# Down projection of a two-layer decoder trunk: tokens stationary, weights moving by 512 columns, sums turned back at the end

## The chip, the core and the metric

The kernel runs as one program on one core of a Trainium2 chip. The metric is device time in microseconds (us) of one execution; lower is better. TensorE (PE in the profile) multiplies a stationary tile of up to 128 x 128 by a moving tile of up to 512 columns and adds into PSUM, which has 8 banks of 512 fp32 columns per partition here. VectorE (DVE) and ScalarE (ACT) read PSUM and prepare operands, SyncE (SP) and GpSimd (POOL) issue DMAs.

## What is computed

Two layers over 576 tokens at once (512 prompt tokens and 64 of a second group). Each layer has a token mixer, then the MLP that this change is about, then a gated embedding. Cut to what matters:

```
D_MODEL = 1024
D_FF = 4 * D_MODEL

def rms_norm(x, w):
    y = x32 * lax.rsqrt(jnp.mean(x32 * x32, axis=-1, keepdims=True) + EPS)
    return (y * w.astype(jnp.float32)).astype(x.dtype)

    u = jnp.square(jax.nn.relu(rms_norm(h, norm_pre_mlp) @ w_up))
    h = h + rms_norm(u @ w_down, norm_post_mlp)
    h = h + jax.nn.sigmoid(h @ w_ple_gate) * (p_i @ w_ple)
```

## The kernel before, in words

Activations lie features by tokens: 128 features on the partitions, the T = 576 tokens on the columns, KT = 8 such tiles for the 1024 model features, FT = 32 for the hidden ones. Every product is made of three in a reduced format: both operands are split into a leading part (`_hi_part`, a copy by ScalarE) and a remainder (`_lo_part`, a subtraction by VectorE), and hi x hi, hi x lo and lo x hi are added up in PSUM. So each weight unit of 128 x 1024 is loaded (512 KB), split by `split_w(i)` on both engines, and used.

The MLP of a layer is laid out in SLOTS = 16 slots. Slot s makes two up tiles: plainly for the first FAST = 3 slots, later from NP = 7 half-size products (`product`, lines 2202 to 2217: 12 matmuls of 288 columns each, 84 in all) into PSUM banks 0, 1, 5, 2, 3, 4, 6, which VectorE adds up. From slot 2 on a slot also carries two units of the down projection, listed by `beside(s)`; what is left stands in `ENDING`. The hidden tiles are taken in CHUNKS = 8 chunks of KD = 4.

Down projection (`down_half`, `down_whole`, lines 2219 to 2237): the weights are stationary, 128 x 128, and the hidden tile moves by HALF = 288 tokens. A unit gives two output tiles `n`, each 4 hidden tiles x 2 halves x 3 parts = 24 matmuls, so 48 per unit, and there are 32 units a layer. The sums are features by tokens, as everything else. After each chunk VectorE adds the 576 columns of a tile into `y` (`add_down`, line 2657).

At the end of the MLP the last chunk is ordered so that work overlaps. Five output tiles are finished whole (`WHOLE`), the last LAST = 3 by halves of the tokens (`HALVES`): first half 0 of all three, then half 1. While TensorE works on half 1, VectorE and ScalarE square and add up half 0 (`square_half`, `accumulate_half`), a matmul with ones sums it over the features (L2297), ScalarE makes 1/rms (`rstd_half`), and VectorE norms, adds to `h` and splits `h` for the first three gate tiles (lines 2793 to 2808), which TensorE takes by halves too (L2269 to 2271, `half_product`). The fourth gate tile begins at L2106.

Who waits is set by semaphores: `side_mm` and `side_ev` count down sums made and read, `half_mm` and `half_ev` the same for the halves, `sq_down` and `acc_down` the squares and their sums, `w_split`, `u_split` and `x_split` the operands that are split, `c_ev` the reads of up products. Each engine's order is the program's.

Of the kernel before, what the change touches and what calls it, by code (L numbers as in the profile page):

```python
# [16 lines left out]
P = 128  # L17
# [52 lines left out]
KD = 4  # L70
# [6 lines left out]
def beside(s):  # L77

    if s < 2:
        return []  # L80
    c, half = divmod(s - 2, 2)
    return [(c, 2 * half)] if s == SLOTS - 1 else [(c, 2 * half), (c, 2 * half + 1)]


ENDING = [(CHUNKS - 1, 0), (CHUNKS - 1, 1), (CHUNKS - 1, 2), (CHUNKS - 2, 3), (CHUNKS - 1, 3)]
# [10 lines left out]
for s in range(SLOTS):  # L96
# [31 lines left out]

LAST = 3
BESIDE = [[(c, 2 * q + e) for c, q in beside(s) for e in range(2)] for s in range(SLOTS)]  # L130
WHOLE = [(CHUNKS - 1, n) for n in range(KT - LAST)]
HALVES = [(CHUNKS - 1, n) for n in range(KT - LAST, KT)]
SIDE = [f"ple{n}" for n in range(KT)] + [f"down{c}{n}" for s in BESIDE for c, n in s] \
    + [f"down{c}{n}" for c, n in WHOLE + HALVES]
D = {name: i for i, name in enumerate(SIDE)}


def chunk_before(c, n):

    return max(b for b in range(c) if f"down{b}{n}" in D)  # L140
# [137 lines left out]
def build(nc, x_t, consts, params, w_first, p_t, s0_in, w_units, ck, cv,  # L278
          y_out, kp_out, kn_out, vp_out, vn_out, ck_out, cv_out, sp_out, ss_out):
    with ExitStack() as ctx:  # L280
# [111 lines left out]
        def used_up(r):  # L392
# [11 lines left out]
            if r < R_GATE:  # L404
                kind, j = WORK[r - R_UP]
                if kind == "up":
                    return (lin_mm, Q[f"up{j}"] + 1) if j < PLAIN else (prod_mm, NP * (j // 2 - FAST) + 2)
                n = 2 * j + 1
                return side_mm, D[f"down{kind}{n}" if (kind, n) not in ((CHUNKS - 2, KT - 1),) else f"down{CHUNKS - 1}{n}"] + 1
# [161 lines left out]
        for layer in range(DEPTH):  # L571
# [1402 lines left out]
            uh_sb, ul_sb = later("u_hi_part", 9216, KT * T), later("u_lo_part", 13824, KT * T)  # L1974
# [4 lines left out]
            XH, XL, UH, UL, Y = (tiles(v) for v in (xh_sb, xl_sb, uh_sb, ul_sb, y_sb))  # L1979
# [64 lines left out]
            def _(sp):  # L2044
# [11 lines left out]
                def store_last(k):  # L2056
                    sp.wait_ge(*at(h_saved[k % 2], 16 * (k // 2)))
                    for half, done in enumerate(((half_ev, LAST + 1), (z_used, KT))):
# [36 lines left out]
            def _(pe):  # L2095
# [106 lines left out]
                def product(s, m):  # L2202
# [4 lines left out]
                    c, n = (BESIDE[s - 1] + [None] * 4)[b_ // 2]  # L2207
                    pe.wait_ge(*at(side_ev, D[f"down{c}{n}"] + 1))
# [10 lines left out]
                def down_half(out, c, n, half, first=True, last=True):  # L2219

                    i = SPLIT.index(R_OF[c, n // 2])
                    pe.wait_ge(*at(w_split, i + 1))
                    wh, wl, t = w_half(wh_sb, i, n % 2), w_half(wl_sb, i, n % 2), slice(half * HALF, (half + 1) * HALF)
                    for k in range(KD):
                        cols, u = slice(k * P, (k + 1) * P), hidden(KD * c + k)
                        nc.tensor.matmul(out, wh[:, cols], UH[:, u, t], start=first and k == 0, stop=False)  # L2226
                        nc.tensor.matmul(out, wh[:, cols], UL[:, u, t], start=False, stop=False)  # L2227
                        mm = nc.tensor.matmul(out, wl[:, cols], UH[:, u, t], start=False, stop=last and k == KD - 1)  # L2228
                    return mm

                def down_whole(ps, c, n):

                    if n == 0:
                        pe.wait_ge(*at(u_split, KD * (c + 1)))
                    for half in range(2):
                        mm = down_half(ps[:, half, 0:HALF], c, n, half)
                    mm.then_inc(*up(side_mm, 1))

                for s in range(SLOTS):
# [7 lines left out]
                    for j, (c, n) in enumerate(BESIDE[s]):  # L2247
                        if s < FAST:
                            pe.wait_ge(*at(*((lin_ev, Q[f"up{2 * s + j}"] + 1) if j < 2 else (mlp_read, 1))))
                        else:  # L2250
                            p = s - FAST
# [760 lines left out]
```

## Time and profile before

| | us |
|---|---|
| median of 3 runs | 1696.4 |
| lowest to highest | 1695.23 to 1700.74 |
| the profiled execution | 1698.36 |
| span of its profile | 1696.6 |
| PE busy in the span | 1652.0 |
| DVE busy | 1101.8 |
| ACT busy | 692.4 |
| mean granted PE clock | 0.992 |

The profile shows one execution. Busy time of PE counts each matmul from its start to a modelled end, and matmuls overlap, so the time that a stream of them costs is the distance from start to start, not the mean duration; both views are among the rows below. A line number is one of the kernel before; for DVE and ACT a line can be that of a helper (`remainder` is L2554, `leading` L2335).

### The profile page before, as it was taken

The numbers are of one execution on the slowest core, as the hardware profiler recorded it, in microseconds if no ns is written. First come the engines' busy times: TensorE is split into PE (matmuls) and PEld (weight loads), VectorE is DVE, ScalarE is ACT, GpSimd is POOL, SyncE is SP. The second block draws the span as 40 slices with busy tenths as digits, with TensorE's granted clock in tenths as the row PEclk, the third lists the DMA queues.
The fourth block names the chain that finished last, engine by engine and source line by source line (L and its number), as shares of the span: only waits on it lengthen the run. The fifth ranks groups of instructions, "written<-read, shape, count | busy, mean of one in ns | idle before, by whom it ended". The sixth has DMA issues, their size and how long they took to land.

```text
span 1696.6 us, 36345 instructions
## 1 busy us (share of the span) xinstructions
PE 1652.0 (97%) x15770; PEld 1532.6 (90%) x15770; DVE 1101.8 (65%) x1771; ACT 692.4 (41%) x1038; POOL 65.1 (4%) x100
## 2 busy tenths in 40 slices
PE   9999998999999999999999998989999999999999
PEld 8888885699999999999998888756999999999998
DVE  6614876536877777777646257765378777777774
ACT  5422426445433333334543323365364333333342
POOL 0002000100000000000000120001000000000000
PEclk9999999999999999999999998999999999999999
DMA  8421558744936745542482133687449356555411
GB/s 328 161 69 48 200 201 349 304 155 155 339 117 215 248 145 206 205 149 85 159 274 87 63 101 129 238 332 288 151 171 339 122 199 243 179 196 185 166 64 69
DMA packets 62814, 315.27 MB, mean 186 GB/s; under 512 B 7360, under 2 KB 10304, under 8 KB 60352
## 3 DMA queue, kind: packets, MB, share of 16 engines
q1 hardware_dynamic: 54944, 207.76, 34.6%
q0 software_dynamic: 7424, 100.47, 16.8%
q10 hardware_dynamic: 288, 4.72, 0.7%
q8 instruction: 125, 2.05, 0.5%
q14 instruction: 33, 0.27, 0.0%
HBM read 297.59 MB, written 115.80 MB: 244 GB/s over the span
## 4 chain that ended last, share of the span: by engine, by line
PE 90%; DVE 5%; ACT 2%; issue 2%; DMA 1%; SPq 0%; DVEq 0%; ACTq 0%
PE pair L2226 7%; PE pair L2228 7%; PE pair L2227 7%; PE pair L2214 6%; PE pair L2216 6%; PE pair L2215 6%; PE pair L977 3%; PE pair L979 3%; PE pair L981 3%; PE pair L1134 2%; PE pair L894 2%; PE pair L896 2%; PE pair L895 2%; PE pair L2188 2%; PE pair L959 2%
## 5 line engine op out<-in xcount | busy, mean ns | idle before, releaser
L2226 PE MATMUL pair<-u_hi_part,w_hi_part 128*128 128x288 f32 x1024 | 302.6, 296 | 1.5 <-DVE y L2657 1.5
L2228 PE MATMUL pair<-u_hi_part,w_lo_part 128*128 128x288 f32 x1024 | 302.3, 295 | 0.0
L2227 PE MATMUL pair<-u_lo_part,w_hi_part 128*128 128x288 f32 x1024 | 301.9, 295 | 0.0
L2554 DVE TENSOR_TENSOR w_lo_part<-raw,w_hi_part 128x1024 fp32r<-128x1024 f32 (+1 forms) x150 | 169.3, 1131 | 83.5 <-ACT w_hi_part L2335 79.9
L2226 PEld LDWEIGHTS pair<-u_hi_part,w_hi_part 128*128 128x128 f32 x1024 | 192.3, 188 | 2.5 <-DVE y L2657 2.4
L2227 PEld LDWEIGHTS pair<-u_lo_part,w_hi_part 128*128 128x128 f32 x1024 | 192.3, 188 | 0.1
L2228 PEld LDWEIGHTS pair<-u_hi_part,w_lo_part 128*128 128x128 f32 x1024 | 192.3, 188 | 0.0
L2335 ACT ACTIVATE w_hi_part<-raw 128x1024 fp32r<-128x1024 f32 (+1 forms) x150 | 144.1, 978 | 87.6 <-PE pair L2216 78.7
L2216 PE MATMUL pair<-x_hi_part,w_lo_part 128*128 128x288 f32 x416 | 122.8, 295 | 0.0
L2215 PE MATMUL pair<-x_lo_part,w_hi_part 128*128 128x288 f32 x416 | 122.6, 295 | 0.0
L2214 PE MATMUL pair<-x_hi_part,w_hi_part 128*128 128x288 f32 x416 | 122.4, 294 | 0.0
L1612 DVE TENSOR_TENSOR win_part<-raw,win_part 128x1024 fp32r<-128x1024 f32 x50 | 61.6, 1234 | 92.5 <-ACT win_part L1377 92.3
L977 PE MATMUL pair<-xn_hi_part,win_part 128*128 128x288 f32 x352 | 113.3, 322 | 2.2 <-issue 2.2
L2686 DVE TENSOR_TENSOR tmp<-tmp,pair 128x288 f32<-128x288 f32 x182 | 82.0, 451 | 49.5 <-PE pair L2216 43.4
L979 PE MATMUL pair<-xn_lo_part,win_part 128*128 128x288 f32 x352 | 107.1, 304 | 0.0
L981 PE MATMUL pair<-xn_hi_part,win_part 128*128 128x288 f32 x352 | 106.8, 303 | 0.0
L1377 ACT ACTIVATE win_part<-raw 128x1024 fp32r<-128x1024 f32 x50 | 52.8, 1055 | 114.4 <-PE pair L961 53.6
L2214 PE MATMUL pair<-t_hi_part,w_hi_part 128*128 128x288 f32 x312 | 92.4, 296 | 0.0
L2215 PE MATMUL pair<-t_lo_part,w_hi_part 128*128 128x288 f32 x312 | 92.2, 296 | 0.0
L2216 PE MATMUL pair<-t_hi_part,w_lo_part 128*128 128x288 f32 x312 | 91.9, 294 | 0.0
L2419 ACT ACTIVATE tmp<-tmp 128x576 f32<-128x576 f32 x64 | 43.9, 687 | 113.8 <-DVE tmp L2691 100.5
L2657 DVE TENSOR_TENSOR y<-y,pair 128x576 f32<-128x576 f32 x102 | 74.4, 748 | 10.5 <-PE pair L2228 10.5
(344 smaller groups left out, 4317.4 us busy)
## 6 DMA issues: line engine op xcount, KB each, us to landing
raw<-w_units SPq DMA_DIRECT2D x210, 512.0 KB, 3.7
ck_out<-ck POOLq DMA_DIRECT2D x16, 3060.0 KB, 15.4
arena<-cv SPq DMA_DIRECT2D x20, 640.0 KB, 6.9
arena<-ck SPq DMA_DIRECT2D x18, 640.0 KB, 8.8
tail<-cv SPq DMA_DIRECT2D x18, 640.0 KB, 11.8
more<-ck SPq DMA_DIRECT2D x12, 640.0 KB, 7.5
h<-ck SPq DMA_DIRECT2D x12, 640.0 KB, 10.3
y_out<-x ACTq DMA_DIRECT2D x2, 2304.0 KB, 9.8
```

What stands on the lines that cost most here:

```text
L977: mm = nc.tensor.matmul(out, wh[:, cols], XH[:, k, t], start=k == 0, stop=False)
L979: mm = nc.tensor.matmul(out, wh[:, cols], XL[:, k, t], start=False, stop=False)
L981: mm = nc.tensor.matmul(out, wl[:, cols], XH[:, k, t], start=False, stop=k == KT - 1)
L2214: nc.tensor.matmul(out, wh[:, cols], TH[tokens][:, k], start=k == 0, stop=False)
L2215: nc.tensor.matmul(out, wh[:, cols], TL[tokens][:, k], start=False, stop=False)
L2216: mm = nc.tensor.matmul(out, wl[:, cols], TH[tokens][:, k], start=False, stop=k == KD - 1)
L2226: nc.tensor.matmul(out, wh[:, cols], UH[:, u, t], start=first and k == 0, stop=False)
L2227: nc.tensor.matmul(out, wh[:, cols], UL[:, u, t], start=False, stop=False)
L2228: mm = nc.tensor.matmul(out, wl[:, cols], UH[:, u, t], start=False, stop=last and k == KD - 1)
L2335: return A(dst, src, ACT.Copy).then_inc(*up(done, 1))
L2554: return tt_(dst, src, hi.bitcast(F32), ALU.subtract).then_inc(*up(done, 1))
L2686: tt_(dst, a, bank[b_][:, 0:HALF], ALU.add).then_inc(*up(c_ev, 1))
```

## The change

The two sides of the down matmul change places. `down_block(c, q, tb)` takes 128 tokens of a hidden tile as the stationary side and 512 columns of a weight unit as the moving one, and adds into one whole bank: five token blocks, four of 128 prompt tokens and a fifth (`tb` = 4) of the 64 others, whose hi and lo parts lie side by side and fill the 128 stationary columns together. A unit is 2 hidden tiles x 2 x 512 columns as before in bytes, but now covers 2 hidden tiles and 512 output features. A block has 2 x 3 matmuls (the fifth 2 x 2), so a unit has 28 where it had 48. Banks 0, 1, 2, 3, 7 hold the five blocks over two units; VectorE reads them after every second unit (`add_block`, 5 x 512 columns where it was 4 x 576). The remainder of a hidden tile is written in two pieces.

Slot 15 carries two units and `ENDING` four. The sums now lie tokens by features, and the norm, the residual and the gates want features by tokens, so `turn` (4 transposes of 128 x 128 per output tile, 32 a layer) and `turn_left` (2 matmuls of 64 columns per tile, 16 a layer, which also add the hi and lo rows of the fifth block) put them back through PSUM, and `take_turned` copies them out. The halves of the ending are gone: both token halves are complete at the same time. The squares (one of 576 columns per tile), their sums and the two matmuls with ones follow the copies.

```diff
+                def down_block(c, q, tb):
+                    i, kk = SPLIT.index(R_OF[c, q]), q % 2
+                    wh, wl = w_part(wh_sb, i), w_part(wl_sb, i)
+                    out = bank[DOWN_BANK[tb]][:, 0:WIDE]
+                    for j in range(2):
+                        u, n = hidden(KD * c + 2 * kk + j), slice(WIDE * j, WIDE * (j + 1))
+                        first, last = kk == 0 and j == 0, kk == 1 and j == 1
+                        if tb < TT:
+                            t = slice(P * tb, P * (tb + 1))
+                            nc.tensor.matmul(out, UH[:, u, t], wh[:, n], start=first, stop=False)
+                            nc.tensor.matmul(out, UL_MAIN[:, u, t], wh[:, n], start=False, stop=False)
+                            mm = nc.tensor.matmul(out, UH[:, u, t], wl[:, n], start=False, stop=last)
+                        else:
+                            nc.tensor.matmul(out, U_LEFT[:, u], wh[:, n], start=first, stop=False)
+                            mm = nc.tensor.matmul(out, U_LEFT[:, u], wl[:, n], start=False, stop=last)
+                    mm.then_inc(*up(side_mm, 1))
...
+                    for c, q in beside(s):
+                        down_ready(c, q)
+                        for tb in token_blocks(c, q):
+                            if q % 2 == 0:
...
+                                place_free(c, q, tb)
+                            down_block(c, q, tb)
...
+                def turn(n, tb):
+                    return nc.tensor.transpose(bank[MAIN_BANK[n]][:, P * tb:P * (tb + 1)], YT[tb][:, P * n:P * (n + 1)], IDENT)
...
+                def turn_left(n):
+                    for e in range(2):
+                        nc.tensor.matmul(left_part(n), YL[n // KD][:, P * (n % KD):P * (n % KD + 1)], IDENT[:, NEW * e:NEW * (e + 1)],
+                                         start=e == 0, stop=e == 1)
...
+                for n in range(KD):
+                    if n >= 2:
+                        pe.wait_ge(*at(half_ev, n - 1))
+                    for tb in range(TT):
+                        mm = turn(n, tb)
+                    mm.then_inc(*up(half_mm, 1))
+                c, q = ENDING[-1]
+                down_ready(c, q)
+                down_block(c, q, TT)
+                for tb in range(TT):
+                    down_block(c, q, tb)
+                    if tb == 0:
+                        pe.wait_ge(*at(half_ev, KD))
+                        pe.wait_ge(*at(side_ev, E[f"down{c}{q}{TT}"] + 1))
+                        for n in range(KD, KT):
+                            turn_left(n)
+                    else:
+                        pe.wait_ge(*at(side_ev, E[f"down{c}{q}{tb - 1}"] + 1))
+                        for n in range(KD, KT):
+                            turn(n, tb - 1)
+                pe.wait_ge(*at(side_ev, len(READ)))
+                for n in range(KD, KT):
+                    turn(n, TT - 1).then_inc(*up(half_mm, 1))
...
+                sums = claim("sum_down")
+                pe.wait_ge(*at(half_ev, KT))
+                pe.wait_ge(*at(acc_down, KT - 1))
...
+                def take_turned(n):
+                    dve.wait_ge(*at(half_mm, n + 1))
+                    nc.vector.tensor_copy(YD[n][:, 0:SEQ], main_part(n))
+                    nc.vector.tensor_copy(YD[n][:, SEQ:T], left_part(n)).then_inc(*up(half_ev, 1))
...
+                for n in range(KD):
+                    take_turned(n)
+                    if n >= 1:
+                        accumulate_down(n)
+                for j, tb in enumerate(token_blocks(*ENDING[-1])):
+                    add_block(*ENDING[-1], tb)
+                    if 1 <= j <= 2:
+                        split_w(I_GATE + j)
+                for n in range(KD, KT):
+                    take_turned(n)
+                    accumulate_down(n)
```

Two places of the order. On TensorE before, at the sum over half 0 (L2297): the down matmuls of half 1 (L2226 to 2228) stand on both sides of it.

```order
L2226 MATMUL pair<-u_hi_part_4488,w_hi_part_4490 128x288
L2227 MATMUL pair<-u_lo_part_4489,w_hi_part_4490 128x288
L2228 MATMUL pair<-u_hi_part_4488,w_lo_part_4491 128x288
L2297 MATMUL pair<-tmp_4493,con 128x288 [waits acc_down,lin_ev]
L2226 MATMUL pair<-u_hi_part_4488,w_hi_part_4490 128x288 [waits w_split]
L2227 MATMUL pair<-u_lo_part_4489,w_hi_part_4490 128x288
```

On TensorE after, the same place (L2347 is the sum over half 0, L2292 `turn`, L2247 to 2249 `down_block`, L2339 to 2341 the first gates):

```order
L2247 MATMUL pair<-w_hi_part_4489,u_parts_4488 128x512
L2248 MATMUL pair<-w_hi_part_4489,u_parts_4488 128x512
L2249 MATMUL pair<-w_lo_part_4490,u_parts_4488 128x512
L2292 MATMUL pair<-con,y_4487 128x128 [waits side_ev]
L2292 MATMUL pair<-con,y_4487 128x128 x3
L2292 MATMUL pair<-con,y_4487 128x128 [waits side_ev]
L2292 MATMUL pair<-con,y_4487 128x128 x3
L2347 MATMUL pair<-tmp_4492,con 128x288 [waits acc_down,half_ev,lin_ev]
L2348 MATMUL pair<-tmp_4492,con 128x288
L2339 MATMUL pair<-x_hi_part_125,w_hi_extra_4505 128x288 [waits x_split,w_split,half_ln,lin_ev]
```

No down matmul is left behind the sum, and between the last transposes and the sum TensorE has nothing. On VectorE before, ahead of the first normed tile (L2799), where the last three tiles come by halves (L2772 adds a half into `y`, L2779 adds up its squares):

```order
L2772 TENSOR_TENSOR y_4487<-y_4487,pair 128x288 [waits half_mm,side_ev]
L2779 TENSOR_TENSOR tmp_4493<-tmp_4493 128x288 [waits acc_down,sq_down] x2
L2563 TENSOR_TENSOR w_lo_extra_4510<-raw,w_hi_extra_4507 128x512 [waits w_hi]
L2563 TENSOR_TENSOR w_lo_extra_4511<-raw,w_hi_extra_4507 128x512
L2799 SCALAR_TENSOR_TENSOR y_4487<-y_4487,par,tmp_4493 128x288 [waits half_rs]
L2772 TENSOR_TENSOR y_4487<-y_4487,pair 128x288 [waits side_mm]
```

On VectorE after, the last two of the four tiles ahead of the first normed tile (L2822); L2789 and L2790 are `take_turned`, L2797 `accumulate_down`:

```order
L2789 COPY y_turned_4494<-pair 128x512 [waits half_mm]
L2790 COPY y_turned_4494<-pair 128x64
L2797 TENSOR_TENSOR tmp_4492<-tmp_4492 128x576 [waits acc_down,sq_down]
L2789 COPY y_turned_4494<-pair 128x512 [waits half_mm]
L2790 COPY y_turned_4494<-pair 128x64
L2797 TENSOR_TENSOR tmp_4492<-tmp_4492 128x576 [waits acc_down,sq_down]
L2822 SCALAR_TENSOR_TENSOR y_turned_4494<-y_turned_4494,par,tmp_4492 128x288 [waits half_rs]
```

Copy, square (on ScalarE, between the two) and sum now stand one behind the other for each of four whole tiles, after the last down sum.

## Rows read from the trace of the kernel before

**Rows 1.** The page: busy share of PE, and shares of the chain that ended last.
```profile
PE 1652.0 (97%) x15770; PEld 1532.6 (90%) x15770; DVE 1101.8 (65%) x1771; ACT 692.4 (41%) x1038; POOL 65.1 (4%) x100
...
PE 90%; DVE 5%; ACT 2%; issue 2%; DMA 1%; SPq 0%; DVEq 0%; ACTq 0%
```
**Rows 2.** Groups by line and shape, PE: count | busy us, mean ns of one | idle before.
```profile
L2226 PE MATMUL pair<-u_hi_part,w_hi_part 128*128 128x288 f32 x1024 | 302.6, 296 | 1.5 <-DVE y L2657 1.5
...
L959 PE MATMUL pair<-win_part,xn_hi_part 128*128 128x512 f32 x128 | 50.2, 392 | 1.1 <-ACT arena L1450 1.1
```
**Rows 3.** Timeline of PE (start us, duration us, ...): slot 4 of layer 0.
```profile
478.44 0.29 PE L2214 MATMUL pair<-x_hi_part,w_hi_part 128*128 128x288 f32 x1
...
489.60 0.30 PE L2226 MATMUL pair<-u_hi_part,w_hi_part 128*128 128x288 f32 x1
...
502.32 0.29 PE L2214 MATMUL pair<-x_hi_part,w_hi_part 128*128 128x288 f32 x1
```
**Rows 4.** Timeline of PE: 512-column matmuls of the V projection.
```profile
74.22 0.39 PE L955 MATMUL pair<-win_part,sample_part 128*128 128x512 f32 x1
...
75.14 0.39 PE L959 MATMUL pair<-win_part,xn_hi_part 128*128 128x512 f32 x1
...
80.36 0.39 PE L961 MATMUL pair<-win_part,xn_lo_part 128*128 128x512 f32 x1
```
**Rows 5.** The same slot: busy time (x instructions) by stretch, and DVE's timeline.
```profile
478.44:502.32 23.88, 23.88 (x182) 23.88 (x181) 17.64 (x26) 8.85 (x12) 0.00 (x0) 1.00 0.28 89
```
```profile
502.52 0.69 DVE L2678 TENSOR_TENSOR w_sums<-raw,inner_sum 128x512 f32<-128x512 f32 x1 [0.87 <-PE pair L2228]
```
**Rows 6.** Timeline of PE: eight transposes, and twelve full-fp32 records (two to a matmul).
```profile
126.02 1.03 PE L1001 MATMUL pair<-con,arena 128*128 128x128 f32 x8
126.81 0.38 PE L977 MATMUL pair<-xn_hi_part,win_part 128*128 128x288 f32 x1
...
333.25 3.18 PE L991 MATMUL pair<-tail,con 128*128 128x288 f32 x12 [0.15 <-issue]
```
**Rows 7.** Timeline of PE: slot 15 to the fourth gate tile, layer 0, then layer 1.
```profile
741.12 0.29 PE L2214 MATMUL pair<-x_hi_part,w_hi_part 128*128 128x288 f32 x1
...
785.56 0.72 PE L2297 MATMUL pair<-tmp,con 128*128 128x288 f32 x2
...
792.51 0.29 PE L2269 MATMUL pair<-x_hi_part,w_hi_extra 128*128 128x288 f32 x1
...
814.74 0.40 PE L2106 MATMUL pair<-x_hi_part,w_hi_part 128*128 128x288 f32 x1 [0.55 <-ACT tmp L2532]
...
1587.09 0.29 PE L2214 MATMUL pair<-x_hi_part,w_hi_part 128*128 128x288 f32 x1
...
1660.71 0.40 PE L2106 MATMUL pair<-x_hi_part,w_hi_part 128*128 128x288 f32 x1 [0.55 <-ACT tmp L2532]
```
**Rows 8.** Timeline of DVE at the end of the MLP, layer 0, and one group of 64-column operations.
```profile
772.22 0.76 DVE L2657 TENSOR_TENSOR y<-y,pair 128x576 f32<-128x576 f32 x1 [1.35 <-PE pair L2228]
...
777.15 0.76 DVE L2584 TENSOR_TENSOR tmp<-tmp 128x576 f32<-128x576 f32 x1
...
787.33 0.52 DVE L2799 SCALAR_TENSOR_TENSOR y<-y,par,tmp 128x288 f32<-128x288 f32 x1 [0.72 <-ACT tmp L2491]
...
789.73 0.46 DVE L2554 TENSOR_TENSOR x_lo_part<-h,x_hi_part 128x288 fp32r<-128x288 f32 x1
```
```profile
L1859 DVE TENSOR_TENSOR x<-tail,pair 128x64 f32<-128x64 f32 x10 | 2.1, 215 | 0.0
```
**Rows 9.** Timeline of ACT: the square behind that addition into y.
```profile
773.01 0.69 ACT L2377 ACTIVATE tmp<-y 128x576 f32<-128x576 f32 x1 [2.09 <-DVE y L2657]
```
**Rows 10.** PE in layer 1 after its longest gap: timeline, then a stretch (0.61 is the clock).
```profile
1032.57 0.75 PE L1134 MATMUL pair<-arena 32*64 32x32 f32 x19 [4.26 <-issue]
...
1034.42 0.44 PE L981 MATMUL pair<-xn_hi_part,win_part 128*128 128x288 f32 x1
```
```profile
1030.00:1040.00 10.00, 7.43 (x84) 7.03 (x84) 2.86 (x6) 0.00 (x0) 0.00 (x0) 0.61 0.32 108
```

More of the change, by code:

```diff
@@ L81, in beside @@
     c, half = divmod(s - 2, 2)
-    return [(c, 2 * half)] if s == SLOTS - 1 else [(c, 2 * half), (c, 2 * half + 1)]
-ENDING = [(CHUNKS - 1, 0), (CHUNKS - 1, 1), (CHUNKS - 1, 2), (CHUNKS - 2, 3), (CHUNKS - 1, 3)]
+    return [(c, 2 * half), (c, 2 * half + 1)]
+ENDING = [(CHUNKS - 1, q) for q in range(4)]
 WORK = [w for s in range(SLOTS) for w in [("up", 2 * s), ("up", 2 * s + 1)] + beside(s)] + ENDING
@@ L407, in used_up @@
                     return (lin_mm, Q[f"up{j}"] + 1) if j < PLAIN else (prod_mm, NP * (j // 2 - FAST) + 2)
-                n = 2 * j + 1
-                return side_mm, D[f"down{kind}{n}" if (kind, n) not in ((CHUNKS - 2, KT - 1),) else f"down{CHUNKS - 1}{n}"] + 1
+                return side_mm, D[f"down{kind}{j}{token_blocks(kind, j)[-1]}"] + 1
             return lin_mm, Q[f"gate{r - R_GATE}"] + 1
@@ L2057, in store_last @@
                     sp.wait_ge(*at(h_saved[k % 2], 16 * (k // 2)))
-                    for half, done in enumerate(((half_ev, LAST + 1), (z_used, KT))):
+                    for half, done in enumerate(((half_ev, KT + 1), (z_used, KT))):
                         sp.wait_ge(*at(*done))
@@ L2217, in product @@
                     mm.then_inc(*up(prod_mm, 1))
[L2219 to L2229, printed above, removed]
@@ new lines, in _ @@
+                pe.wait_ge(*at(side_ev, E[f"down{CHUNKS - 1}1{TT}"] + 1))
+                for n in range(KD):
[7 more added lines that the diff above has]
+                c, q = ENDING[-1]
+                down_ready(c, q)
+                down_block(c, q, TT)
@@ L2303, in _ @@
                         claim("gate1")
-                        pe.wait_ge(*at(side_ev, len(SIDE)))
                     for s in range(KT + BEHIND[-1]):
-                        if half == 0 and s == 4:
-                            pe.wait_ge(*at(acc_down, KT - 1 + LAST))
-                            nc.tensor.matmul(sums[:, 1, 0:HALF], ONES, ACC[:, HALF:T], start=True, stop=True).then_inc(*up(lin_mm, 1))
                         if s < KT:
@@ new lines, in _ @@
+                split_w(I_GATE - 2)
+                split_w(I_GATE - 1)
+                for tb in token_blocks(CHUNKS - 1, 1):
+                    add_block(CHUNKS - 1, 1, tb)
+                split_w(I_GATE)
+                for n in range(KD):
+                    take_turned(n)
[5 more added lines that the diff above has]
+                        split_w(I_GATE + j)
@@ L2797, in _ @@
                             rstd("sum_down")
-                        y = part(Y[:, k], half)
+                        y = part(YD[k], half)
                         stt(y, y, par[:, W_DOWN + k:W_DOWN + k + 1], part(RS, half), ALU.mult, ALU.mult).then_inc(*up(y_normed, 1))
@@ L2803, in _ @@
                         h = part(H[:, k], half)
-                        tt_(h, h, part(Y[:, k], half), ALU.add).then_inc(*up(h_down, 1))
+                        tt_(h, h, part(YD[k], half), ALU.add).then_inc(*up(h_down, 1))
                     if m >= 2:
```

238 lines of the change are left out of this document (93 added, 145 removed).

## The prediction, made before the changed kernel was run

> **What bounds the kernel now.** I read the page first. PE is busy for 97% of the span and carries 90% of the chain that ended last [rows 1], so a change to the largest group of matmuls counts in full, and time on DVE or ACT counts only where PE waits for it. Next the groups by line: the three lines of the down projection have 1024 matmuls each, with a mean of 296 ns [rows 2]. That mean is a duration, not a price: the matmuls overlap. So the third view is PE's timeline of one slot. From the first product (478.44) to the first down matmul (489.60) are 84 matmuls in 11.16 us, and from there to the next slot (502.32) 96 in 12.72 us [rows 3]: start to start 132.5 ns, no gaps. The down projection costs 3072 x 0.1325 = 407.0 us of the whole. The trap is to compare durations: 296 ns for 288 columns against 392 for 512 [rows 2] would promise 3072 x 0.296 - 1792 x 0.392 = 207 us. Both durations overlap the next matmul, and neither is paid.
>
> **The stream of down matmuls.** Per layer 32 units of 48 matmuls become 32 of 28: 3072 become 1792 over both layers. The trace of before has the new form in its V projection (tokens stationary, 512 weight columns moving). Between 75.14 and 80.36 lie 23 of them, so 227.0 ns each, and the four that handle the 64 tokens (two with 128 and two with 64 stationary columns) take 0.92 us, 230 ns each [rows 4]. The change has 1536 of the first kind (348.7 us) and 256 of the second (58.9 us): 407.6 us. That is 0.6 us more than before. The reason can be read from the two spacings: (227.0 - 132.5) / (512 - 288) = 0.422 ns a column, which leaves 11 ns a matmul that does not depend on the columns. Fewer matmuls save 1280 x 11 = 14 us, and the columns grow from 884,736 to 917,504, since the fifth block spends full passes on 64 tokens: 32,768 x 0.422 = 14 us. The two cancel. Bounds: if the fixed part vanished in the new order, 1792 x 0.011 = 20 us less; if every new matmul cost the 230 ns of the dearer kind, 5 us more. I take the measured row, as it is the same form with the same kind of operands.
>
> A rule speaks for a large gain. The Trainium skill ("TensorE: Matmul & The Clock Gate", section Back-to-back issue gap) gives a sustained spacing of about 131 ns for 512 columns when weight loads and matmuls alternate. By that rule the new stream would be an estimated 235 us. The V projection, with a weight load before each matmul, shows 227 ns, so the trace disagrees, and the measurement decides.
>
> **Slots 2 to 15.** A slot's PE work stays 11.16 + 56 x 0.2274 = 23.9 us. DVE is busy 17.64 of a slot's 23.88 us [rows 5]. It gets five additions of 512 columns for four of 576 (2560 columns for 2304, about +0.3 us) and two extra pieces of 64 columns (0.215 us each [rows 8], +0.4): 18.4 of 23.9. So DVE stays cover, not bound. Timing within the slot: all five banks are now read late, after the second unit. At the end of a slot the first four blocks are done 4.99, 3.63, 2.27 and 0.91 us before the last matmul, the fifth with it. The next products want bank 0 at once, bank 1 after 1.6 us, bank 2 after 4.8 and bank 3 after 6.4. DVE has read banks 0 and 1 before the slot ends, banks 2 and 3 about then. What is queued behind these reads is `outer_sums`, which waits for the end of the slot anyway (idle 0.87 us until the last down matmul [rows 5]). Slack is over 1.5 us at each. I put the slots at zero; 0.5 us a slot would be 13 us over the 26 steady slots, and I keep half of that for the range. ACT's work and the weight DMAs (same units, same bytes, same splits, one unit moved from the ending into slot 15) keep their order and lie under PE: zero.
>
> **The ending, per layer.** Here before spends 73.62 us from the first product of slot 15 to the fourth gate tile, in either layer [rows 7]. The count of its content: 84 + 288 + 144 matmuls of 132.5 ns = 68.4 us and the sums 0.7, so 4.5 us are waits and restarts. Now the same stretch after, with zero at the first product of slot 15:
> - products 11.2, five units of 28 (6.37 each) 31.9: 43.0.
> - Turning the first four tiles. Eight transposes took 0.79 us to the next matmul, 0.1 each; a full-fp32 matmul has two records, 0.26 us each for 288 columns [rows 6]. `turn_left` has 64 columns and a new weight load each time; its row is missing, and between 0.26 x 64/288 = 0.06 and the 0.1 of a transpose I take 0.1 a record, 1.6 us for eight matmuls. First tile turned at 45.2.
> - DVE copies 512 and 64 columns: 0.78 us, from 0.76 for 576 in one [rows 8] plus a second start. ACT's square starts 0.03 after (772.22 + 0.76 to 773.01) and takes 0.69 [rows 8, 9], the sum of squares 0.76, of which the next operation sees about 0.7 [rows 8]. One tile is therefore 2.2 us, one after the other, since DVE's order is copy, sum, copy. Two copies, sum, then two tiles, and the addition of block 4: DVE is there at 53.2. PE has turned its tiles and done two blocks of the last unit by 49.7 and waits for that addition: **3.5 us idle**.
> - Then `turn_left` 1.6, three blocks of 1.36, three groups of transposes 0.43, each covering a DVE addition: 59.9 + 0.4; the addition of the last block and the last transposes end at 61.0.
> - Four tiles x 2.2 = 8.8: 69.8. PE has nothing to do: **the exposed chain**. Before, this chain ran under the down matmuls of half 1 (785.56 lies 6.9 us ahead of the last of them at 792.4).
> - From the sum to the first normed tile 1.77 us (785.56 to 787.33), from there to the first split tile 2.4 (787.33 to 789.73) [rows 7, 8]: 74.0. PE waits here too.
> - The first three gate tiles: 21.5 us before (792.51 to 814.0), held by DVE at 1.17 us a tile and by PE at 9 x 0.1325 = 1.19. The same here, and 0.7 until the fourth: 96.2.
>
> So 96.2 - 73.6 = 22.6 us more in a layer, 45 us in two. Some 5 of the 22.6 are PE work for turning, the rest is waiting.
>
> As to transposes, the trace pays 0.1 us for one in a row [rows 6]. The Trainium skill (same page, Part 4: PE-mode transpose) gives about 275 ns in a kernel. By that figure the 64 transposes would be an estimated 18 us where mine are 6; it would not turn the sign.
>
> **The clock.** After its longest gap (4.26 us) PE's granted clock was 0.61 of full on average over 10 us, with matmuls of 0.44 us instead of 0.29 [rows 10]: that is the 1.2 GHz level, and at that level a 288-column matmul costs 0.24 us (start to start) instead of 0.13. So that gap cost about 10 x 0.39 = 3.9 us of PE's full clock. The change brings two gaps a layer, 3.5 and some 13 us long (with only two short sums in it). Bounds: nothing, if the work behind them runs at the full clock, and 4 x 3.9 = 16 us. I take 1.5 us each, 6 in all, since behind the long gap DVE's 1.17 us a tile hides part of a slower PE.
>
> **Sum.** 1698.4 (the profiled execution) + 0.6 + 45 + 6 = 1750; it lies 2 us above the median of the runs, so 1748 for the median.
>
> **Rivals.**
> A, the forecast: 1748, own range 1735 to 1764. The low end has no clock loss (-6), `turn_left` at 0.06 a record (-3) and 2.0 us a tile (-3); the high end has most of the clock's upper bound (+9) and half a wait in the slots (+7).
> B, faster: the spacing of the new matmuls is not set by their columns. If they followed each other as the 288-column ones do, 1792 x 0.1325 = 237 us instead of 407.6, less 170: 1578. It decides from the point where a new matmul costs under 0.2274 - 51/1792 = 199 ns. For it speaks only that the weight loads' share is high (PEld 90% [rows 1]); against it the V projection, where each matmul has its weight load too and waits for nothing [rows 4]. The middle form, a lost fixed part, gives 1748 - 20 = 1728, still slower.
> C, slower still: the late reads of the banks stall the products in each slot. Price 1 us x 26 slots: 1774. It decides from 1.5 us of lateness on DVE. Against it speak 5.5 us of free DVE time a slot.
> D, the chain at the end is hidden after all (the copies and squares overlap better than one after the other): 8.8 and 3.5 us a layer come to half, and no gap is long: 1748 - 12 - 6 = 1730, also slower.
>
> **How the numbers follow.** A 0.72, B 0.04, C 0.10, D 0.12, and 0.02 that nothing measurable happens. Range 1728 to 1768: it takes in A and D and leaves C's end and B out, 0.15 or so. Measurements of this kernel can tell about 0.3% from no change. Faster 0.04 (B), same 0.02, slower 0.94.
>
> **What would show it.** In the profile after: the down lines with 1792 matmuls of 0.39 us at 227 ns spacing; a slot of 23.9 us; from the first product of slot 15 to the fourth gate tile 96 us, with PE idle behind DVE's copies and sums of squares, and a clock under 1 behind the gaps. Wrong if the spacing is under 199 ns (B), if slots are longer than 24.2 us (C), or if the ending is under 88 us (D).

## The result, and the profile after

The changed kernel takes 1754.7 us (median, 1753.0 to 1758.8), the kernel before in the same comparison 1698.3 (1695.2 to 1700.7). The ratio is 1.034, interval 1.031 to 1.036: slower, by 56 us. The profiled execution of after has a span of 1751.1 us, that of before 1696.6, so 54.5 us more to explain.

The page of after: busy shares, the chain that ended last, and PE's groups of the down projection's blocks 0 to 3 (busy us, mean ns; the fifth block's 256 matmuls have two lines of their own, with 390 and 389 ns).
```profile
PE 1678.0 (96%) x14618; PEld 1484.4 (85%) x14618; DVE 1137.1 (65%) x1891; ACT 691.2 (39%) x1032; POOL 65.0 (4%) x100
...
PE 91%; DVE 3%; ACT 2%; issue 2%; DMA 1%; SPq 0%; DVEq 0%; ACTq 0%
...
L2247 PE MATMUL pair<-w_hi_part,u_parts 128*128 128x512 f32 x512 | 200.9, 392 | 0.0
L2248 PE MATMUL pair<-w_hi_part,u_parts 128*128 128x512 f32 x512 | 200.7, 392 | 0.0
L2249 PE MATMUL pair<-w_lo_part,u_parts 128*128 128x512 f32 x512 | 200.5, 392 | 0.0
```
The page alone does not show a loss: PE's share fell by one point from [rows 1], and the groups look cheaper than those of [rows 2]. It takes the timeline. Here is PE in the same slot of layer 0 as [rows 3] (start us, duration us): first product, first down matmul, the first and the last of 24 down matmuls in a row, next slot's product. Below it the slot's busy times (PE, PEld, DVE, ACT, POOL, then the clock), which answer to [rows 5].
```profile
485.31 0.29 PE L2232 MATMUL pair<-x_hi_part,w_hi_part 128*128 128x288 f32 x1
...
496.46 0.40 PE L2247 MATMUL pair<-w_hi_part,u_parts 128*128 128x512 f32 x1
...
502.85 0.39 PE L2247 MATMUL pair<-w_hi_part,u_parts 128*128 128x512 f32 x1
...
508.07 0.39 PE L2249 MATMUL pair<-w_lo_part,u_parts 128*128 128x512 f32 x1
...
509.20 0.29 PE L2232 MATMUL pair<-x_hi_part,w_hi_part 128*128 128x288 f32 x1
```
```profile
485.31:509.20 23.89, 23.89 (x141) 21.66 (x140) 18.31 (x29) 8.85 (x12) 0.00 (x0) 1.00 0.27 88
```
A slot takes 23.89 us where it took 23.88, and the 512-column matmuls start (508.07 - 502.85)/23 = 227 ns apart. The stream neither gains nor loses.

The time is in the ending. PE's timeline from the first product of slot 15 to the fourth gate tile, layer 0 by its main steps, layer 1 by its first and last row. A bracket is the idle time before, and who ended it.
```profile
748.13 0.29 PE L2232 MATMUL pair<-x_hi_part,w_hi_part 128*128 128x288 f32 x1
...
792.80 1.04 PE L2292 MATMUL pair<-con,y 128*128 128x128 f32 x8
...
801.73 3.64 PE L2297 MATMUL pair<-con,rsp 128*128 128x64 f32 x16 [3.74 <-DVE rsp L2686]
805.13 0.77 PE L2247 MATMUL pair<-w_hi_part,u_parts 128*128 128x512 f32 x1
...
807.77 0.60 PE L2292 MATMUL pair<-con,y 128*128 128x128 f32 x4
...
821.95 1.30 PE L2347 MATMUL pair<-tmp,con 128*128 128x288 f32 x2 [8.91 <-DVE tmp L2797]
823.04 1.17 PE L2348 MATMUL pair<-tmp,con 128*128 128x288 f32 x2
827.03 0.58 PE L2339 MATMUL pair<-x_hi_part,w_hi_extra 128*128 128x288 f32 x1 [2.83 <-DVE x_lo_part L2580]
...
848.40 0.30 PE L2120 MATMUL pair<-x_hi_part,w_hi_part 128*128 128x288 f32 x1
...
1615.20 0.29 PE L2232 MATMUL pair<-x_hi_part,w_hi_part 128*128 128x288 f32 x1
...
1715.39 0.29 PE L2120 MATMUL pair<-x_hi_part,w_hi_part 128*128 128x288 f32 x1
```
That is 100.27 us in layer 0 and 100.19 in layer 1, against 73.62 in either [rows 7]: 26.6 more per layer, 53.2 of the 54.5. What makes PE wait stands on DVE's timeline, here for the last four tiles of layer 0: copies of 512 and 64 columns, then the sum of squares, which waits 0.75 us for ACT's square each time.
```profile
812.75 0.69 DVE L2789 COPY y_turned<-pair 128x512 f32<-128x512 f32 x1 [0.42 <-PE pair L2292]
813.36 0.21 DVE L2790 COPY y_turned<-pair 128x64 f32<-128x64 f32 x1
814.32 0.76 DVE L2797 TENSOR_TENSOR tmp<-tmp 128x576 f32<-128x576 f32 x1 [0.75 <-ACT tmp L2515]
815.00 0.68 DVE L2789 COPY y_turned<-pair 128x512 f32<-128x512 f32 x1
...
821.04 0.76 DVE L2797 TENSOR_TENSOR tmp<-tmp 128x576 f32<-128x576 f32 x1 [0.75 <-ACT tmp L2515]
824.29 0.95 DVE L2822 SCALAR_TENSOR_TENSOR y_turned<-y_turned,par,tmp 128x288 f32<-128x288 f32 x2 [2.49 <-ACT tmp L2527]
```
And the granted clock (the fraction after PE's busy time and count) by stretches of the same ending:
```profile
796.00:798.00 2.00, 1.99 (x9) 1.00 0.02 4
798.00:801.70 3.70, 0.00 (x0) 0.89 0.00 0
801.70:805.20 3.50, 3.47 (x17) 0.50 0.27 74
805.20:808.20 3.00, 3.00 (x12) 0.59 0.24 94
808.20:812.00 3.80, 3.80 (x22) 1.00 0.28 87
812.00:822.00 10.00, 0.75 (x6) 0.63 0.05 19
822.00:831.50 9.50, 6.67 (x21) 0.50 0.00 0
831.50:848.40 16.90, 16.90 (x129) 1.00 0.10 32
```
0.50 is the 1.2 GHz level. The clock falls to it within each of the two gaps, in which PE stands idle, and is back at 1.00 by 808.2 and by 831.5, when PE has been at work again since 801.73 and since 827.03.

### The profile page after: what moved, and what is told of

Read it like the earlier page. It is cut to its first block, busy times and chain, and to the rows that moved or that the text cites. A ratio compares the mean times of both kernels' runs of the same rounds, so it can differ in the third digit from the quotient of the medians.

```text
span 1751.1 us, 34123 instructions
## 1 busy us (share of the span) xinstructions
PE 1678.0 (96%) x14618; PEld 1484.4 (85%) x14618; DVE 1137.1 (65%) x1891; ACT 691.2 (39%) x1032; POOL 65.0 (4%) x100
## 4 chain that ended last, share of the span: by engine, by line
PE 91%; DVE 3%; ACT 2%; issue 2%; DMA 1%; SPq 0%; DVEq 0%; ACTq 0%
PE pair L2248 7%; PE pair L2247 7%; PE pair L2249 7%; PE pair L2232 6%; PE pair L2233 6%; PE pair L2234 6%; PE pair L976 3%; PE pair L978 2%; PE pair L980 2%; PE pair L893 2%; PE pair L1278 2%; PE pair L1133 2%; PE pair L895 2%; PE pair L894 2%; PE pair L2202 2%
## 5 line engine op out<-in xcount | busy, mean ns | idle before, releaser
L2247 PE MATMUL pair<-w_hi_part,u_parts 128*128 128x512 f32 x512 | 200.9, 392 | 0.0
L2248 PE MATMUL pair<-w_hi_part,u_parts 128*128 128x512 f32 x512 | 200.7, 392 | 0.0
L2249 PE MATMUL pair<-w_lo_part,u_parts 128*128 128x512 f32 x512 | 200.5, 392 | 0.0
L2249 PEld LDWEIGHTS pair<-w_lo_part,u_parts 128*128 128x128 f32 x512 | 96.6, 189 | 20.5
L2247 PEld LDWEIGHTS pair<-w_hi_part,u_parts 128*128 128x128 f32 x512 | 96.8, 189 | 19.3
L2248 PEld LDWEIGHTS pair<-w_hi_part,u_parts 128*128 128x128 f32 x512 | 96.7, 189 | 19.3
L2686 DVE TENSOR_TENSOR y<-y,pair 128x512 f32<-128x512 f32 x126 | 86.2, 685 | 39.4 <-PE pair L2249 38.9
L1376 ACT ACTIVATE win_part<-raw 128x1024 fp32r<-128x1024 f32 x50 | 52.8, 1056 | 114.4 <-PE pair L960 53.6
```

The source lines that it names most:

```text
L2247: nc.tensor.matmul(out, UH[:, u, t], wh[:, n], start=first, stop=False)
L2248: nc.tensor.matmul(out, UL_MAIN[:, u, t], wh[:, n], start=False, stop=False)
L2249: mm = nc.tensor.matmul(out, UH[:, u, t], wl[:, n], start=False, stop=last)
L2686: ins = tt_(y, y, ps, ALU.add)
```

## Experiments

Theory: the stream is neutral, and the loss is the turned sums' tail, made of three things: the chain on DVE and ACT that no longer lies under down matmuls, PE's own work for the turning, and the half clock behind the two gaps. The rivals: the stream itself is slower (a weight load for each matmul, or the slots held by DVE), or the gaps and the clock are harmless since something else decides.

To compare endings without what other stretches do, I count in every trace from the first turning matmul (the end of the last unit but one; 791.07 in after) to the first gate matmul: in after 827.03 - 791.07 = 35.96 us, and 35.92 in layer 1.

**The first gap.** The three sums of squares of the first four tiles go behind the fifth block's addition; nothing else moves.
```
-                for n in range(KD):
-                    take_turned(n)
-                    if n >= 1:
-                        accumulate_down(n)
+                for n in range(KD):
+                    take_turned(n)
                 for j, tb in enumerate(token_blocks(*ENDING[-1])):
                     add_block(*ENDING[-1], tb)
+                    if j == 0:
+                        for n in range(1, KD):
+                            accumulate_down(n)
```


> The changed kernel (1754.7 us) with VectorE's order altered at the ending only: the first four turned tiles are copied one after another, the fifth block's addition follows at once, and their three sums of squares come behind it. My theory: the 3.74 us for which TensorE waits on that addition in each layer comes from those sums; without it the gap goes, and with it the half clock behind it (the 16 turning matmuls back to 1.7 from 3.4 us, the block behind them to 1.4 from 2.6 us), together 6.7 us per layer, so 1741 us, 13 to 14 less. Rival 1, the clock falls for another reason than the gap: only the 3.7 us per layer come back, 1747 us. Rival 2, the gap is no loss since the chain behind the last block decides (VectorE, ScalarE): 1754 us.

Measured 1737.9 us (1733.9 to 1741.6), 1.023 of before (1.020 to 1.026). Its timeline of PE (layer 0) has no gap ahead of the fifth block's turning, and the clock stays:
```profile
789.09 1.89 PE L2297 MATMUL pair<-con,rsp 128*128 128x64 f32 x16
790.79 0.48 PE L2247 MATMUL pair<-w_hi_part,u_parts 128*128 128x512 f32 x1
```
The 16 turning records take 1.70 us instead of 3.40 and the first gate comes at 29.18 instead of 35.96: 6.78 us per layer, 13.6 in two, as expected (14). The median moved by 16.8; the rest lies outside the endings. Both rivals fall: the gap counts, and more than its own 3.74 us.

**The clock behind the first gap, by itself.** The changed kernel, with matmuls into an unused PSUM bank in the gap.
```
                     if tb == 0:
+                        pe.wait_ge(*at(half_ev, KD - 1))
+                        for _ in range(24):
+                            nc.tensor.matmul(bank[MAIN_BANK[KT - 4]][:, 0:SEQ // 2], UH[:, hidden(KD * c), 0:P],
+                                             w_part(wh_sb, SPLIT.index(R_OF[c, q]))[:, 0:SEQ // 2], start=True, stop=True)
                         pe.wait_ge(*at(half_ev, KD))
```


> The changed kernel with 24 matmuls of 256 columns added per layer, whose result nobody reads, on TensorE in the first gap of the ending (behind the third tile's copy; 2.8 us of work). Nothing else moves. Theory: half of what this gap costs is the clock behind it. The granted clock stays at 2.4 GHz, the 16 turning matmuls behind it take 1.7 instead of 3.4 us and the block behind them 1.4 instead of 2.6 us: 3 us per layer less, 1749 us. Rival, the clock behind the gap has another cause: no change or the filler's overhang on top, 1755 us.

Measured 1750.8 us, but from 1738.7 to 1755.6, too wide to carry a 5.6 us step. The trace carries it. PE's timeline of the layer 0 ending: filler, then the turning of the fifth block, at the same distance from the first turning (10.67 us) as in after (10.66).
```profile
802.05 3.03 PE L2324 MATMUL pair<-w_hi_part,u_parts 128*128 128x256 f32 x24
805.93 1.97 PE L2298 MATMUL pair<-con,rsp 128*128 128x64 f32 x16 [0.85 <-DVE rsp L2691]
807.70 0.48 PE L2248 MATMUL pair<-w_hi_part,u_parts 128*128 128x512 f32 x1
```
The granted clock behind the filler, PE alone (busy time and count, clock):
```profile
805.90:808.00 2.10, 2.07 (x17) 1.00 0.00 0
```
The turning takes 1.77 us, the first gate matmul comes at 33.16 instead of 35.96 (33.17 in layer 1). So 2.8 us per layer of the first gap's cost are the clock alone: PE waited for the same addition equally long, and only what it did meanwhile differs.

**The second gap.** The kernel of the first experiment, with the copy of the next tile ahead of the sum of squares of the one before.
```
                 for n in range(KD, KT):
                     take_turned(n)
-                    accumulate_down(n)
+                    if n > KD:
+                        accumulate_down(n - 1)
+                accumulate_down(KT - 1)
```


> The kernel of e1_first, and for the last four tiles the copy of the next tile is placed ahead of the sum of squares of the one before. Theory: in the changed kernel each of the last four tiles costs VectorE 2.24 us, of which it waits about 0.9 us for ScalarE's square; with the copies ahead, a tile costs 1.5 us, four of them 6 instead of 9.05 us, so 2 to 3 us per layer less than e1_first: 1735 us. Rival, ScalarE's square (about 0.9 us each behind each copy) is as long as what is freed: the same as e1_first, 1741 us.

Measured 1731.3 us (1728.9 to 1735.2), 1.020 of before (1.016 to 1.023). The gap ahead of the sums, PE's timeline of layer 0:
```profile
807.98 1.30 PE L2347 MATMUL pair<-tmp,con 128*128 128x288 f32 x2 [5.84 <-DVE tmp L2797]
```
5.84 us instead of 8.91, first gate at 26.13 instead of 29.18: 3.05 per layer. DVE's order alone, with no instruction added or dropped, gives back 9.8 us of the 26.6 per layer.

**Without the norm's squares.**
```
-                    if n >= 3:
-                        act.wait_ge(*at(acc_down, n - 2))
-                    A(ACC if n == 0 else TMP[n % 2], YD[n], ACT.Square).then_inc(*up(sq_down, 1))
+                    if n == 0:
+                        A(ACC, YD[n], ACT.Square).then_inc(*up(sq_down, 1))
```
All calls of `accumulate_down` are left out too, and PE's two matmuls with ones wait for the one square (`sq_down`) instead of the sums (`acc_down`). The outputs of this kernel are not those of the model; it only serves to time the ending.

> Leaves out part of the computation: the square of the first tile alone is taken, the other seven squares and the seven sums of the down projection's norm are not. Everything else, turning included, stays. Theory: what is exposed on VectorE and ScalarE at the ending is then the copies (0.9 us a tile) and the norm itself, so the 3.7 us gap and the half clock behind it go (6.7 us per layer) and the second gap of 8.9 us shrinks by four times 1.3 us (5.3 us per layer), together 12 per layer: 1730 us. What is then left over the kernel before, some 32 us or 16 per layer, is the turning itself, the exposed copies and norm, and the clock. Rival, TensorE's own additional work (transposes, half clock behind the second gap) is the loss and not the chain of the norm: 1747 us or more.

Measured 1728.7 us (1716.9 to 1729.1), 1.016 of before (1.012 to 1.020). First gate at 22.60 and 23.19: 13.4 and 12.7 us less than after, 26.1 in all, and the median moved by 26.0. So half of the ending's 53.2 us is the chain of squares and what it brings about; the other half is still there when only one square is taken. In layer 0 the two matmuls with ones also ran at the full clock (0.56 us from start to start instead of 1.09), which is most of the difference between 22.60 and 23.19.

**PE's work for the turning, doubled.** The kernel with both orders changed, with the fifth block's tiles turned twice.
```
-                    for e in range(2):
+                    for e in range(4):
+                        e %= 2
                         nc.tensor.matmul(left_part(n), YL[n // KD][:, P * (n % KD):P * (n % KD + 1)], IDENT[:, NEW * e:NEW * (e + 1)],
```


> The kernel of e2_both (1731.3 us) with the turning of the fifth block made twice (32 matmuls of 64 columns more per layer, result unchanged). It doubles one suspected cost, TensorE's own work for the turning. Theory: TensorE is the bound between the last unit and the last turning, so all of it shows: 2 x 1.7 = 3.4 us per layer, 6.8 in all, 1738 us. Rival, the turning lies beside VectorE's copies and additions, which set the time of the ending: under 0.5 us per layer, 1731 to 1732 us.

Measured 1743.3 us (1740.7 to 1745.8), 1.027 of before (1.024 to 1.030). PE's timeline of its layer 0, the first turning and what follows:
```profile
790.72 3.68 PE L2298 MATMUL pair<-con,y 128*128 128x64 f32 x32
794.23 1.04 PE L2292 MATMUL pair<-con,y 128*128 128x128 f32 x8
```
32 records in 3.51 us, where 16 take 1.72 to 1.73. The first gate moved from 26.13 to 29.68, by 3.55 us, and the two turnings take 1.76 and 1.79 us more (8.54 instead of 6.78 from the first turning to the second, 3.49 instead of 1.70 for the second): it is paid in full, none of it lies beside DVE. The median moved by 12, not by 7. In the profiled executions the difference is 11.0 us, and nearly all but the endings' 7.1 comes before the ending of layer 0, which begins 3.8 us later; there the mixer of layer 0 had a granted clock of 0.74 in one stretch of 20 us, and 0.83 in the kernel it is compared with. These rows are of this kernel and then of that one:
```profile
320.00:340.00 20.00, 15.64 (x228) 0.74 0.33 117
```
```profile
320.00:340.00 20.00, 16.27 (x197) 0.83 0.37 118
```
A median difference of 2 to 4 us says nothing here about an edit of the ending; the distance inside the ending does.

**The clock behind the second gap.** The kernel with both orders changed, with 44 matmuls (256 columns, result unused) ahead of the sums' wait and 24 more between the sums and the first gate.
```
+                for _ in range(44):
+                    nc.tensor.matmul(bank[DOWN_BANK[3]][:, 0:SEQ // 2], UH[:, hidden(KT - 1), 0:P],
+                                     UH[:, hidden(KT - 1), 0:SEQ // 2], start=True, stop=True)
                 sums = claim("sum_down")
...
+                for _ in range(24):
...
                 claim("gate0")
                 pe.wait_ge(*at(half_ln, 1))
```


> The kernel of e2_both (1731.3 us) with matmuls of 256 columns added on TensorE whose result nobody reads: 44 in the ending's second gap (behind the last turning, 5.8 us idle) and 24 between the sums of squares and the first gate (2.8 us idle). Theory: these two gaps cost, beside their own length, a half clock behind them: the sums' matmuls start 1.1 us apart instead of 0.56 and the first 14 to 20 gate matmuls 0.24 instead of 0.13. With the granted clock held, 0.5 us come off at the sums and 1.6 to 2 us at the gates, 2.1 to 2.6 us per layer: 1726.6 us. Rival, the half clock there does not come from the gaps: 1731 us, or up to 1733 with some overhang of the filler.

Measured 1733.9 us (1725.0 to 1737.2): no gain, and the theory's size is wrong. The granted clock was held, as the stretches from the filler through the gates show (the first and last of three):
```profile
803.00:809.40 6.40, 5.87 (x48) 1.00 0.07 29
...
813.90:835.60 21.70, 20.60 (x147) 1.00 0.08 26
```
The first gate comes at 25.55 instead of 26.13, the 0.5 us of the sums (in layer 1 at 25.56 instead of 26.11). But the gates then take as long as before: 813.96 to 835.12 = 21.16 us at the full clock, against 21.27 (813.06 to 834.33) with half the clock in their first 4 us. PE's timeline of the gates tells why: at the full clock it waits for DVE's split tiles at the start, and for ACT at the fourth gate tile.
```profile
813.96 0.37 PE L2339 MATMUL pair<-x_hi_part,w_hi_extra 128*128 128x288 f32 x1 [0.44 <-DVE x_lo_part L2586]
...
814.92 0.40 PE L2339 MATMUL pair<-x_hi_part,w_hi_extra 128*128 128x288 f32 x1 [0.33 <-DVE x_lo_part L2586]
...
835.12 0.40 PE L2120 MATMUL pair<-x_hi_part,w_hi_part 128*128 128x288 f32 x1 [0.49 <-ACT tmp L2564]
```
The next new tiles start at 816.09 and 817.26, DVE's 1.17 us apart; from there on PE runs without a wait up to the fourth gate tile. With half the clock the first tiles lost time that PE otherwise spends waiting. So the half clock behind the second gap (5.84 us of idle time in this kernel) costs about 0.6 us per layer, not 2.1 to 2.6: 0.58 and 0.11 us in layer 0, 0.55 and 0.02 in layer 1.

**The stream: the fixed part of a matmul.** In blocks 0 to 3 ten of twelve matmuls are made of two with 256 columns.
```
+                            def down_mm(stat, mov, s0, s1):
+                                if s0 or s1:
+                                    return nc.tensor.matmul(out, stat, mov[:, n], start=s0, stop=s1)
+                                for e in range(2):
+                                    n_ = slice(WIDE * j + HW * e, WIDE * j + HW * (e + 1))
+                                    mm = nc.tensor.matmul(out[:, HW * e:HW * (e + 1)], stat, mov[:, n_], start=False, stop=False)
+                                return mm
```


> The changed kernel, in which ten of the twelve matmuls of every group of blocks 0 to 3 of the down projection are made of two of 256 columns with the same stationary side, so 1280 matmuls more and as many columns. It measures what the prediction's stream term rests on: a matmul costs its columns at the clock and a fixed 11 to 13.6 ns, whatever its width. Theory: 1280 x 11 to 13.6 ns = 14 to 17 us more than the changed kernel's 1754.7, so 1769 to 1772 us, and pairs of halves that start 0.118 to 0.12 us apart where the whole one took 0.227. Rival, a weight load of its own holds each matmul to the spacing of the 288-column ones (0.1325 us): 0.038 us x 1280 = 49 us more, 1803 us.

Measured 1768.1 us (1760.4 to 1777.4): 13.4 more than the changed kernel. Its timeline of one block in a slot of layer 0, PE:
```profile
500.46 0.64 PE L2253 MATMUL pair<-w_hi_part,u_parts 128*128 128x256 f32 x4
500.93 0.40 PE L2253 MATMUL pair<-w_lo_part,u_parts 128*128 128x256 f32 x2
501.17 0.64 PE L2253 MATMUL pair<-w_hi_part,u_parts 128*128 128x256 f32 x4
501.65 0.40 PE L2250 MATMUL pair<-w_lo_part,u_parts 128*128 128x512 f32 x1
501.88 0.65 PE L2253 MATMUL pair<-w_hi_part,u_parts 128*128 128x256 f32 x4
```
This block holds 11 matmuls in 1.42 us (500.46 to 501.88) where six took 6 x 0.227 = 1.36: 12 ns for each matmul more, at equal columns. A longer distance says it best, as no mixer lies in it: from the first down matmul to slot 15 are 306.13 us in both layers, where after has 299.46. These 26 units hold 520 matmuls more, so 12.8 ns each. The rival of a floor by the weight loads (1803 us) falls.

**The stream: is it PE everywhere?** For the fifth block the matmuls with the low part of the weights are left out.
```
-                            nc.tensor.matmul(out, U_LEFT[:, u], wh[:, n], start=first, stop=False)
-                            mm = nc.tensor.matmul(out, U_LEFT[:, u], wl[:, n], start=False, stop=last)
+                            mm = nc.tensor.matmul(out, U_LEFT[:, u], wh[:, n], start=first, stop=last)
```


> Leaves out part of the computation: for the fifth block (the 64 new tokens in both halves of the split) the matmuls with the low part of the weights, 128 of 512 columns in both layers. Theory: the stream is bound by TensorE's columns everywhere, so all of their 128 x 0.227 = 29.1 us comes off: 1725.6 us. Rival, the slots are held by another engine or by the weights (VectorE's additions, 0.69 us for each block, or the transfers): less than half of it comes off, above 1740 us.

Measured 1725.5 us (1719.9 to 1730.0): 29.2 less than the changed kernel, 128 x 0.228. The traces say it without the mixers: from the first down matmul to the first turning are 328.35 and 328.34 us, where after has 342.40 and 342.39. That is 14.05 us for 62 matmuls in each layer, 0.227 each, so DVE's 18.3 of 23.9 us in a slot and the transfers hide behind PE and hold nothing up. Only the last unit's two matmuls of a layer bring nothing: PE's gap behind them grows from 3.74 to 4.17 us.

## Why the prediction was right, and where its terms were off

The forecast was 1748 us, range 1728 to 1768, slower; measured 1754.7. Case A it was, for the reason given. In the profiled executions the rise is 54.5 us, where the sum had 51.8 (0.6, twice 22.6 and 6): the endings are 2.0 us over it, the stream 0.2 under it, and 0.9 us lie in parts that the sum had at zero. Step by step:

- **Stream, +0.6.** Right. From the first down matmul of layer 0 to slot 15 are 299.46 us after (448.67 to 748.13) and 299.28 before, 0.2 us. The spacing is the 227 ns of [rows 4], and the fixed part taken from two spacings, 11 ns, was measured as 12 to 12.8 at 256 columns in the timeline and as 13.4/1280 = 10.5 from the medians, which are the rougher measure (1760.4 to 1777.4 us). The cancelling of fewer matmuls and more columns is real. The 131 ns that the Trainium skill ("TensorE: Matmul & The Clock Gate", Back-to-back issue gap) gives for 512 columns are shown by no row of after either: its 512-column matmuls start 227 ns apart in the slots.
- **Slots, zero.** Right: 23.89 us against a predicted 23.9, DVE 18.31 against 18.4. Case C is out, and the late reads of the banks cost nothing.
- **The ending, +22.6, and the clock, +3 a layer.** Measured +26.6 against 25.6 together. The steps, from the first product of slot 15: units through the last but one 42.94 (43.0 predicted); first tile turned 45.3 (45.2); fifth block's addition 52.8 to 53.5 (its end predicted at 53.2); PE idle 3.74 (3.5); 2.24 us a tile (2.2). Up to here the list of steps held to 0.4 us.
- The next step is the one that was off: the first copy of the last four tiles began at 812.75 - 748.13 = 64.6, not at 61.0. The working had the turning 1.6 and a block 1.36 at full clock; they took 3.40 and 2.64 us at half, 3.1 of these 3.6 us. That was not forgotten, it was put down in the clock term, but by an average of 1.5 us for each gap. The runs give 2.8 us for the first gap and about 0.6 for the second (measured with both orders changed, where that gap is shorter), 6.8 us over both layers against 6. The sum was nearly right, the shares were not: I had reasoned that behind the long gap DVE hides part of the slow PE, and it hides nearly all, while behind the short one stands work that is PE's alone. The upper bound of 3.9 us for a gap was also too high as a price of the clock: of the 10 us of [rows 10], PE stood idle for 2.6, and 7.43 x 0.39 = 2.9 us (an estimate) is near the 2.8 us of the first gap.
- Sum to first normed tile 2.34 us (1.77), of which 0.5 is the sums at half clock. From there to the first gate 2.74 (2.4). The fourth gate tile came 21.4 after the first instead of 22.2: the gates met no wait for their fourth tile.
- **PE's work for the turning.** The transposes of 128 columns and the records of 64 columns were both priced at 0.1 us each. Measured: 16 records of 64 columns in 1.73 us, four transposes in 0.36 us (807.77 to 808.13). Both hold. The 275 ns of the Trainium skill (same page, Part 4: PE-mode transpose) are the time that one transpose takes, and as such the trace agrees with them, as PE's group of after shows:
```profile
L2292 PE MATMUL pair<-con,y 128*128 128x128 f32 x64 | 9.6, 278 | 1.8 <-DVE y_turned L2790 1.0 <-DVE y L2686 0.7
```
  The mean is 278 ns, and yet four in a row cost 0.36 us. Where the prediction gave 18 us by that figure, it multiplied the 275 by the number of transposes, which is the very trap that it had named for the matmuls: a duration is not a price.
- Case B (spacing under 199 ns) is out by the spacing, case D (a hidden chain) by the waits, both of which stand in the timeline.

Of the 56 us between the medians, 53 are the two endings. 0.4 is the stream. What is left is 1 to 3 us, and that it is so little is luck: in the profiled executions the first down matmul of layer 0 comes 6.8 us later than before (448.67 against 441.84), and from the fourth gate tile of layer 0 to the first down matmul of layer 1 it is 5.7 us less (467.34 against 473.06). Both lie within what the ten traces show, kernels with the same mixers: 439.9 to 452.9 us for the first distance, 467.3 to 476.9 for the second. The prediction had put these parts at zero; no experiment says what moves them.

What the ending's 26.6 us per layer consist of, step by step in the order of the experiments, as the mean of both layers: the first gap with its clock 6.8 (shown by its removal), the sum of squares as a serial link in the last four tiles 3.05 (shown), the rest of the squares 3.2 (13.05 without them, less 9.8; the matmuls with ones at the full clock in layer 0 are in it). What stays is some 13.5 us. Of it PE's turning is about 7, now that no gap covers it: twice 1.7 for the fifth block, 1.0 and 1.1 for the first 16 transposes (792.80 to 795.46 without 0.48 us of waiting), and four times 0.36 for the rest. That it is paid in full was tested on the fifth block's part alone. The other 6.5 us or so would be the last copies (0.75 us a tile) and the norm without down matmuls beside them; that part is argued from the timeline and not tested.

No version beat the kernel before. The best, both orders changed and no work left out, is 1731.3 us, 1.020 of it.

## What to carry to other kernels

Price a change of tile shape by start-to-start spacings at both shapes, and split them into a part per column and a part per instruction; where columns and instructions move against each other the gain can be zero, however different the durations in the groups look. Then ask what the new layout makes late: here the whole price was a tail, since the sums that lie by tokens are turned, squared and normed after the last block, when PE has nothing left to cover it. The norm runs over the features, and these lie along the columns before the turning, so the squares could also be taken and summed there, row by row; that order was not run, and nothing here says what it would cost. In such a tail put on the shared engine first what another engine waits for: two changes in DVE's order were worth 9.8 us per layer, without one instruction less.

## What the runs showed of the hardware

A gap of 3.74 us on PE cost 6.8 us. In the changed kernel the granted clock was 0.89 on average within it and 0.50 in the 3.5 us behind it, with 64-column records 0.21 us apart instead of 0.11 and 512-column matmuls 0.43 instead of 0.23; with PE busy on filler until 0.85 us before the same point it stayed at 1.00. The half clock made up 40% of this gap's price (2.8 of 6.8 us), where the prediction had 1.5 of 5.0. The opposite case is the second gap, with both orders changed: at half clock, or at the full one, the gates behind it took 21.3 and 21.2 us, since DVE's 1.17 us per tile set the pace of the first ones. In these two gaps the price of the lower clock was decided by who is the bound behind the gap: the longer one, 5.84 us, cost 0.6 us and the shorter one 2.8.

A line of 0.422 ns a column and 11 ns a matmul, taken from the spacings at 288 and 512 columns, comes within 2 ns of what the matmuls of 256 columns cost (12 to 12.8 ns for each one more), all with a weight load each.
